# Gathers of expert rows on the cores with 256 tokens: how many may be ahead of the rows in use

## What was changed

`paced` is true where the program is built for the window of 256 tokens. There gather j, for j of 19 and more, waits for block j - 3 in place of block j - 19. Slots, order and sizes of the gathers stay the same, and so does the program of the other cores.

```diff
     NROWS = len(rows)
+    paced, UNUSED = k.window < T, 3
     ps = k.ps
...
                 if j >= NROWS:
-                    pool.wait_ge(row_used, j - NROWS + 1)
+                    pool.wait_ge(row_used, j - (UNUSED if paced else NROWS) + 1)
```

## What the kernel has to compute

```python
s_top, i_top = lax.top_k(sc, PEER_TOPK)
...
best_s, best_pos = lax.top_k(cand_s, PEER_TOPK)
expert_idx = jnp.take_along_axis(cand_i, best_pos, axis=-1)
gates = jax.nn.softmax(best_s, axis=-1)
...
u = peer_u[idx]                                             # (128 tokens, 128 experts, 1024)
act = jax.nn.gelu(jnp.einsum("td,ted->te", x_blk, u), approximate=False)
return jnp.einsum("te,ted->td", g * act, peer_v[idx])
```

## Baseline

| | before |
|---|---|
| median of 3 runs | 482.59 us (482.02 to 486.52) |
| profiled execution | 480.05 us |
| span of the slowest core (3) in it | 478.3 us |
| spans of cores 0, 2, 4, 6 (256 tokens) | 427.0, 427.6, 430.8, 426.9 us |
| spans of cores 1, 3, 5, 7 (512 tokens) | 476.4, 478.3, 476.7, 476.3 us |
| gathers issued from, to: core 0 | 219.6 to 363.0 us |
| gathers issued from, to: core 3 | 275.5 to 420.8 us |
| core 0: start of the first, the 17th and the 20th dot product | 252.8, 276.7, 285.4 us |
| bytes of the gathers, each core | 67.11 MB |

### Profiler output for the unedited kernel

One profiled execution on the slowest core, in us unless ns is written; L12 is line 12 of the kernel. 1 busy time (PEld: TensorE's weight loads), 2 busy tenths in 40 slices (PEclk: granted clock), 3 DMA queues, 4 the chain that ended last, 5 costly groups with the idle time before them and its releaser, 6 DMA issues.

```text
span 478.3 us, 9309 instructions; the slowest of 8 cores (426.9 to 478.3 us)
## 1 busy us (share of the span) xinstructions
PE 363.1 (76%) x3778; PEld 163.0 (34%) x3778; DVE 302.3 (63%) x664; ACT 150.1 (31%) x331; POOL 126.1 (26%) x135
## 2 busy tenths in 40 slices
PE   7998979898897799999987784076566666576663
PEld 2454433477665456445442341011011111011110
DVE  3787959965855785565541699998445444446562
ACT  4479794524557456122301122111000000000000
POOL 2870000002298000000000076057333444431000
PEclk9999999997999899999999889589555555556567
DMA  6825242213261421477999999999999999999991
GB/s 241 263 79 188 88 139 86 84 45 88 66 191 41 97 48 47 95 172 199 322 342 315 347 332 344 328 334 352 319 335 344 354 338 330 336 394 423 423 403 40
DMA packets 20847, 111.35 MB, mean 233 GB/s; under 512 B 2624, under 2 KB 3008, under 8 KB 10688
## 3 DMA queue, kind: packets, MB, share of 16 engines
q0 software_dynamic: 9504, 67.11, 39.3%
q1 hardware_dynamic: 10880, 43.37, 30.0%
q10 hardware_dynamic: 416, 0.23, 0.2%
HBM read 110.24 MB, written 0.26 MB: 231 GB/s over the span
## 4 chain that ended last, share of the span: by engine, by line
PE 28%; DMA 28%; DVE 20%; issue 8%; ACT 6%; another core or an unknown queue 5%; POOL 3%; SPq 1%; ACTq 0%; DVEq 0%
DMA arena<-in_peer_uv_dram,arena 19%; DMA arena<-in_sub_keysT_dram 6%; PE ps L622 4%; PE ps L481 3%; PE ps L829 3%; POOL arena L1871 3%; DVE arena L1218 2%; PE ps L602 2%; PE ps L1709 2%; PE ps L746 2%; PE ps L690 2%; DMA arena<-in_w_in_dram 2%; PE ps L751 2%; ACT arena L975 1%
## 5 line engine op out<-in xcount | busy, mean ns | idle before, releaser
L1709 PE MATMUL ps<-arena 128*64 128x512 f32 x256 | 106.7, 929 | 70.9 <-DVE arena L1840 70.9
L1871 POOL DMA_INDIRECT arena<-in_peer_uv_dram,arena x62 | 71.0, 1146 | 196.6 <-DVE arena L1796 121.4
L1847 DVE CUSTOM_DVE_ANT_0 arena<-arena 128x1024 f32<-128x1024 f32 x64 | 78.4, 1225 | 67.2 <-DMA arena<-in_peer_uv_dram,arena 67.0
L1709 PEld LDWEIGHTS ps<-arena 128*64 128x64 f32 x256 | 19.5, 184 | 158.1 <-issue 158.1
L1749 ACT ACTIVATE arena<-arena 128x1 f32<-128x1 f32 x64 | 13.0, 203 | 148.9 <-DVE arena L1847 148.9
L481 PE MATMUL ps<-arena 128*128 128x65 f16 (+2 forms) x408 | 50.1, 281 | 5.2 <-DVE arena L1218 5.2
L1585 POOL TENSOR_TENSOR arena<-arena,consts 128x512 f32<-128x512 f32 x20 | 25.8, 1331 | 92.2 <-PE ps L530 75.6
L481 PEld LDWEIGHTS ps<-arena 128*128 128x128 f16 (+1 forms) x408 | 25.8, 98 | 32.1 <-issue 7.9
L622 PE MATMUL ps<-arena 64*64 64x64 f32 x1152 | 23.2, 225 | 6.5 <-issue 4.3
L1218 DVE SCALAR_TENSOR_TENSOR arena<-arena 128x1024 f16<-128x1024 f32 (+1 forms) x18 | 20.8, 1157 | 10.5 <-ACT arena L975 10.5
L622 PEld LDWEIGHTS ps<-arena 64*64 64x64 f32 x1152 | 20.0, 137 | 19.8 <-issue 14.9
(11 more groups left out here) (332 smaller groups left out, 541.9 us busy)
## 6 DMA issues: line engine op xcount, KB each, us to landing
arena<-in_w_in_dram SPq DMA_DIRECT2D x18, 512.0 KB, 3.8
arena<-in_w_gate_dram SPq DMA_DIRECT2D x16, 512.0 KB, 5.6
arena<-in_w_q_dram SPq DMA_DIRECT2D x8, 1024.0 KB, 27.4
arena<-in_w_out_dram SPq DMA_DIRECT2D x8, 512.0 KB, 14.2
arena<-in_xT_dram SPq DMA_DIRECT2D x4, 512.0 KB, 6.0
arena<-in_mla_w_o_dram SPq DMA_DIRECT2D x4, 512.0 KB, 5.3
arena<-in_rw_w_o_dram SPq DMA_DIRECT2D x4, 512.0 KB, 9.1
arena<-in_peer_uv_dram,arena POOLq DMA_INDIRECT x66, 43.2
```

The lines of the kernel that those rows point to most:

```text
L1709: last = pe.matmul(ps[HALF[b], 5 + b], weights[:, j % 4], rows[s][:, D + b * T:D + (b + 1) * T], start=False, stop=j == PICKS - 1)
L1847: dve.tensor_tensor_reduce(junk, rows[s][:, 0:D], xrep, 1.0, 0.0, ALU.mult, ALU.add, dots[:, j:j + 1]).then_inc(dot_done, 1)
L1871: pool.indirect_dma_start(rows[s], None, io["peer_uv"], bass.IndirectOffsetOnAxis(ap=index[:, j:j + 1], axis=0)).then_inc(row_ld[s], 16)
```

## Measured

The kernel now needs 9.4% more time.

The change made the kernel slower: 529.78 us (527.66 to 531.81, 4 runs) against 484.0 us (482.02 to 486.52), a ratio of 1.094 with a 95% interval of 1.086 to 1.102. Times here are medians of all executions; the ratios leave out the few in which the cores of one die showed a lower clock and ended later (two of the twelve of the first experiment).

The account below looks back on a forecast made before the run. The 512-token cores, ending at 476 to 478 us, were taken to set the end, helped only through shared bandwidth. From a gain between nothing and 7.4 us it took 5.5 us and predicted 477 us, range 468 to 485.

Parts of the forecast that it names:

- three gathers share a loop of 3.85 + 6.3 = 10.15 us, 3.38 us a row: On core 0 after the start, three gathers share the loop from dot to landing: 3.38 us a row, before about 3.1.
- Almost nothing lost at the start: On core 0, the 20th gather is issued at 280.6 instead of 258.0 us and lands about 287: almost nothing lost.
- A shared limit that hands bandwidth to the 512-token cores: While both kinds of core stream expert rows, two cores share near 676 GB/s; what core 0 leaves can reach core 3.
- two extremes: On core 3, either it gets all that core 0 leaves, gaining 7.4 us, or whole stretches alternate, gaining nothing.
- The way to a slower kernel: Core 0's loop over 12.5 us, 4.2 us a row, core 0 last, near 487 us; slower by over 1%: chance 0.08.
- The gain that the forecast argued for: 512-token cores end earlier on bandwidth that core 0 leaves: 5.5 us taken; faster by over 1%: chance 0.5.

Follow-up runs that it names:

- the first experiment: The changed kernel with its wait on block n - 3 kept, but each block's weights built right after its own dot product on the 256-token cores: 479.25 us.

## Afterwards

### Why the prediction was wrong

The forecast was 477 us, a little faster than before; the kernel took 529.78 us, against 484.0 before.

**The main cause.** Each core fetches its expert rows in gathers of 1.05 MB; a row here is what one gather brings. On the cores with 256 tokens a wait on block n - 3 leaves two gathers under way, not three, and two can't cover the time from issue to release. VectorE builds the weights of a block only after the dot product of the next row, so a row that has landed counts as used only when the next one has landed too. In the changed kernel, with the neighbour core streaming, the loop took 10.55 us (3.85 us from a row's dot product to the issue of the next gather, 6.7 us from there to its landing); shared by two, it gave a row every 5.28 us. Over the 42 rows from the 20th to the 62nd, the last ten of which came faster as the neighbour was done, it was 5.07 us in place of 3.08, and that is 83.6 of the 99.0 us by which core 0 ended later. With nothing but the order on VectorE changed, so that a block's weights follow its own dot product, the same wait on block n - 3 took 479.25 us and 3.93 us a row. With that order and a wait on block n - 2, which puts two gathers back into the loop, the kernel took 543.33 us (one run) and 5.21 us a row. With the order left alone and a wait on block n - 4, which leaves three, it took 472.6 us.

**The step that failed: "three gathers share a loop of 3.85 + 6.3 = 10.15 us, 3.38 us a row".** The loop's length was nearly right (10.55 us measured); the number that shares it was wrong, two for three. The forecast's own 10.15 us divided by two are 5.08 us, and 5.07 were measured; so close a match is in part luck, as the landing took 6.7 us while the neighbour streamed and 5.5 us after. The error could have been seen before: in the source the weights of row j - 1 stand behind the dot product of row j, and the 3.85 us from a dot to the next issue, read from the trace, ran from one row's dot to the release by the block before it. The forecast took both ends of that stretch for the same row.

**Almost nothing lost at the start: off by some 5 us.** The 20th gather was forecast to be issued at 280.6 and to land about 287. It was issued at 286.1, and its row was read at 292.4. Of the 5.5 us, 2.4 are the wait for the 18th dot product, by which the 17th block too was held back. The other 3.0 are the 17th dot product itself, which started at 279.8 in place of 276.7 us; the first dot of that execution was already 3.7 us later, before the change could act.

**A shared limit that hands bandwidth to the 512-token cores: right.** Before, core 0 and core 1 drew 338 and 339 GB/s from 330 to 410 us. After, core 1 drew 414 while core 0 drew 199, and core 1 ended at 454.2 in place of 476.4 us. But 199 + 414 is 613 GB/s, not 677: core 1 was close to the most that one core was seen to draw (422), and the rest went unused. The forecast had set the gain between two extremes, one in which a 512-token core takes all that its neighbour leaves and one in which it gains nothing. The first fits as long as the slower core takes enough: with three gathers in the loop and the old order on VectorE the two drew 281 + 388 = 669 GB/s.

The Trainium skill, HBM Reference, section Specifications (TRN2), says that the two cores of a pair share about 716 GB/s and that one alone gets about 425. The trace agrees on the second (422 GB/s for a core whose neighbour has ended); for the first it shows less, 677 GB/s with both full, and the measurement decides here.

**The way to a slower kernel: the right direction, far too small.** The forecast's case for it was a loop over 12.5 us, shared by three, for 4.2 us a row and an end near 487 us. The loop stayed shorter than that, and the time went 43 us beyond 487, through the number and not through the length. Nor do its own terms give 487: 1.1 us more for each of some 43 rows put the end of core 0, 427 us before, near 476. The chance for slower by over 1% was 0.08.

**The gain that the forecast argued for exists at three gathers.** With the wait on block n - 4 the kernel took 472.6 us, a ratio to the kernel before of 0.982 (0.978 to 0.986), and core 0 ended at 464.0 and core 1 at 465.8 us. A row came every 3.77 us rather than every 3.38: the forecast took the landing at 6.3 us, the shortest one of the kernel before, and with three under way it was 7.4 us in the median of those in the loop. That core 0 was slower than forecast was no loss there, as it ended with the others, and the gain, 9.4 us, was larger than the forecast 5.5.

The Trainium skill, DMA: Bandwidth & Descriptors, section Anatomy of one DMA — SWDGE (gpsimd) path, gives a fixed 2.0 us and bytes / 436e3 for the time of one DMA in us; for a row of 1.05 MB that is an estimate of 4.4 us. The shortest landing in the changed kernel, with two gathers under way, took 5.4 us from the start of GpSimd's instruction, 1.0 us more.

### What to carry to other kernels

A wait "block n - k used" doesn't leave k transfers under way: subtract what the consumer holds back, here one block, because its last step runs after the first step of the next. Then take the loop (from landing over use and release to issue, and to the next landing, with the landing time at that depth), divide it by what is left, and compare that with the time of one transfer. Here three gathers in the loop slowed a core that had ended early (464.0 in place of 427.0 us) and four nearly left it alone (433.3 us). Two cost 57 us against three, four only 9 us, so one too few cost more than one too many.

### What the runs showed of the hardware

The time from issue to landing of a 1.05 MB gather on core 0, with the neighbour streaming, grew with the number under way: 6.7 us with two, 7.4 with three, 8.5 with four (medians of those issued from 300 to 440 us, with the wait on block n - 3, n - 4 and n - 5). With 3.85 us from dot to issue, the loop divided by the number is then 5.3, 3.8 and 3.1 us. At four the DMA engines of core 0 are full (busy share 0.99), and more bring nothing: with up to 18 under way, before, a row took 3.08 us against 3.09. Cores 0 and 1 drew 677 GB/s together when both had full queues, 656 to 669 when core 0 had three gathers in the loop, and 607 to 613 when it had two.

That the neighbour's traffic lengthens the loop can be seen too, and it is small: in the changed kernel core 0's rows came every 5.28 us from 300 to 440 us, with a median landing of 6.7 us, and every 4.71 us after 457 us, with 5.5 us, when the 512-token cores had ended. So even with the neighbour done, a row took half as long again with two gathers as the 3.08 us before.
